# Delta mixer: triangular inverses doubled on compact 64-wide diagonal parts, turned by VectorE, joined by a corner step

**Profile.** The page is one execution under the profiler, slowest core; times in us unless marked ns, Lnnn a source line. Parts: engine busy times, 40 slices in busy tenths (PEclk is TensorE's granted clock), DMA queues, the critical chain, the costliest instruction groups (busy, mean ns, idle before and its releaser), DMA issues.

```text
span 3174.7 us, 50332 instructions
## 1 busy us (share of the span) xinstructions
PE 3083.7 (97%) x21054; PEld 2799.4 (88%) x21054; DVE 2286.7 (72%) x2593; ACT 1675.9 (53%) x1700; POOL 112.7 (4%) x121
## 2 busy tenths in 40 slices
PE   7999999999999999999999999999899999998999
PEld 7999999999999788788888888899789999995899
DVE  7965688847656688889888888689665536447355
ACT  3446444435565677777777777643334314435343
POOL 0004000000040000000000000000000001000000
PEclk8999999989999999999999999999999999998999
DMA  9640387735403499999999999745234544540353
GB/s 362 248 173 1 107 304 302 287 112 182 164 1 107 155 364 368 366 361 373 361 371 368 362 368 369 298 153 182 107 120 177 182 158 166 187 154 11 120 183 122
DMA packets 130026, 703.07 MB, mean 221 GB/s; under 512 B 11184, under 2 KB 15552, under 8 KB 74048
## 3 DMA queue, kind: packets, MB, share of 16 engines
q1 hardware_dynamic: 118816, 650.30, 55.8%
q0 software_dynamic: 6880, 48.24, 3.9%
q10 hardware_dynamic: 4160, 2.12, 0.3%
HBM read 698.50 MB, written 1.07 MB: 220 GB/s over the span
## 4 chain that ended last, share of the span: by engine, by line
PE 90%; DVE 5%; ACT 2%; issue 1%; DMA 1%; POOL 1%; SPq 0%; ACTq 0%; DVEq 0%
PE banks L500 24%; PE banks L501 24%; PE banks L502 24%; PE banks L441 3%; PE banks L621 1%; PE banks L603 1%; DVE ring_low L1327 1%; PE banks L451 1%; PE banks L1071 1%; DMA ring<-in_wall 1%; DVE big L1327 1%; PE banks L496 1%; PE banks L823 1%; PE banks L609 1%; POOL tail L2884 1%
## 5 line engine op out<-in xcount | busy, mean ns | idle before, releaser
L1327 DVE TENSOR_TENSOR ring_low<-ring,parts 128x2048 fp32r<-128x2048 f32 x586 | 1336.1, 2288 | 375.6 <-ACT parts L2374 340.5
L500 PE MATMUL banks<-parts 128*128 128x256 f32 (+1 forms) x3968 | 1240.5, 313 | 14.7 <-DVE tail_parts L1327 6.6
L501 PE MATMUL banks<-tail_parts,parts 128*128 128x256 f32 x3744 | 1061.4, 283 | 0.0
L2374 ACT ACTIVATE parts<-ring 128x2048 fp32r<-128x2048 f32 x250 | 479.1, 1916 | 777.2 <-PE banks L502 732.3
L502 PE MATMUL banks<-parts,ring_low 128*128 128x256 f32 x3072 | 869.4, 283 | 0.0
L500 PEld LDWEIGHTS banks<-parts 128*128 128x128 f32 x3968 | 754.3, 190 | 56.6 <-issue 12.4
L2476 ACT ACTIVATE parts<-ring 128x2048 fp32r<-128x2048 f32 x336 | 644.9, 1920 | 217.2 <-DMA ring<-in_wall 214.5
L501 PEld LDWEIGHTS banks<-tail_parts,parts 128*128 128x128 f32 x3744 | 711.4, 190 | 2.0 <-issue 1.9
L502 PEld LDWEIGHTS banks<-parts,ring_low 128*128 128x128 f32 x3072 | 585.2, 191 | 0.0
L502 PE MATMUL banks<-parts,tail_parts 128*128 128x512 f32 x896 | 352.6, 394 | 0.0
L501 PE MATMUL banks<-ring_low,parts 128*128 128x512 f32 x896 | 352.4, 393 | 0.0
(11 more groups left out here) (441 smaller groups left out, 3385.1 us busy)
## 6 DMA issues: line engine op xcount, KB each, us to landing
ring<-in_wall SPq DMA_DIRECT2D x616, 1024.0 KB, 6.5
big<-in_wall POOLq DMA_DIRECT2D x40, 1024.0 KB, 5.4
big<-in_w_k POOLq DMA_DIRECT2D x1, 2048.0 KB, 8.0
big<-in_w_v POOLq DMA_DIRECT2D x1, 2048.0 KB, 13.3
big<-bias_table ACTq DMA_DIRECT2D x2, 1024.0 KB, 7.9
constants<-in_con SPq DMA_DIRECT2D x1, 1249.5 KB, 9.6
x<-in_x SPq DMA_DIRECT2D x1, 1024.0 KB, 6.8
big<-big POOLq DMA_DIRECT2D x16, 64.0 KB, 4.9
```

Of the source, the lines that this page charges most:

```text
L500: pe.matmul(o, high, in_high, start=start, stop=False, **kw)
L501: pe.matmul(o, high, in_low, start=False, stop=False, **kw)
L1327: return ve.tensor_tensor(out, a, b, op)
L2374: act(parts(w_high(room, n), UNIT), ring[n % RING][:, :], ACT.Copy).then_inc(sem("w_high"), 1)
```

**Starting point.**

- time, median of 3 runs: 3178.85 us (3176.92 to 3179.04)
- profiled execution: 3176.51 us
- its span: 3174.7 us
- TensorE matmuls busy (PE): 3083.7 us, 97%
- TensorE weight loads busy (PEld): 2799.4 us, 88%
- VectorE busy (DVE): 2286.7 us, 72%
- ScalarE busy (ACT): 1675.9 us, 53%
- GpSimd busy (POOL): 112.7 us, 4%

**Computes.**

```python
lmat = jnp.where(strict, beta[..., :, None] * kk * decay, 0.0)
amat = lmat + jnp.eye(DN_CHUNK, dtype=lmat.dtype)
rhs = jnp.concatenate([v * beta[..., None], k * (beta * jnp.exp(g))[..., None]], axis=-1)
sol = lax.linalg.triangular_solve(amat, rhs, left_side=True, lower=True, unit_diagonal=True)
u, w = sol[..., :DV], sol[..., DV:]
qk = jnp.einsum('bnhcd,bnhed->bnhce', q, k) * decay
q_dec = q * jnp.exp(g)[..., None]
```

**Change tried.** Each 128x128 matrix is taken as two diagonal parts of width 64 and one corner of 64x64. The diagonal parts of all 16 matrices lie compactly as 128 partitions by 16 x 64 columns: the upper part on partitions 0 to 63, the lower on 64 to 127. Six levels double the inverses of these parts, in two groups of eight matrices. A level multiplies by the matrix itself (V), masks on VectorE with a negated mask, multiplies again, adds on VectorE, and VectorE turns the sum (in 32x32 blocks). The last level and a corner step fill the 128-wide inverses. Three products (one split in two operations) go from VectorE to GpSimd. The ScalarE copies out of the steps go, and the silu, exp and sigmoid that stood between them now come one after the other. The negated masks are made once, by ScalarE.

TensorE:

```diff
-                for s in range(6):
-                    for q in range(4):
-                        pe.wait_ge(*at("level_mask", 4 * s + q + 1, l, 24))
...
-                        for c in range(4):
-                            mm = pe.matmul(bank[q][:, c * P:(c + 1) * P], block(LTS, q, c), block(SLOT["E"], q, c),
-                                           start=True, stop=True)
...
-                        for c in range(4):
-                            mm = pe.transpose(bank[4 + q % 2][:, c * P:(c + 1) * P], block(SLOT["E"], q, c), ident)
...
-                            mm = pe.matmul(bank[6 + q % 2][:, c * P:(c + 1) * P], inverse_t, u, start=True, stop=True)
+                def squares(b, g, lhs, rhs, halves=(0, 1)):
+                    for c in range(8 * g, 8 * g + 8):
+                        for h in halves:
+                            mm = pe.matmul(bank[b][SQ * h:SQ * h + SQ, c % 8 * SQ:(c % 8 + 1) * SQ], lhs(c, h), rhs(c, h),
+                                           start=True, stop=True)
+                    return mm
...
+                for s in range(LEVELS):
+                    for g in range(2):
+                        if s:
+                            pe.wait_ge(*at("level_f", 2 * (s - 1) + g + 1, l, 2 * LEVELS - 2))
...
+                        squares(V_BANK[g], g, low_of, compact(FC) if s else lambda c, h: level_square(LEVELS, h)).then_inc(sem("level_v"), 1)
+                    for g in range(2 if s else 0):
+                        pe.wait_ge(*at("level_vc", 2 * s + g + 1, l, 2 * LEVELS))
+                        pe.wait_ge(*at("level_e", 2 * (s - 1) + g + 1, l, 2 * LEVELS))
+                        squares(F_BANK[g], g, compact(EC), compact(VC64)).then_inc(sem("level_p"), 1)
+                pe.wait_ge(*at("qk_out", 4, l, 4))
+                for g in range(2):
+                    squares(E_BANK[g], g, compact(VC64), compact(EC), (0,)).then_inc(sem("level_p"), 1)
+                for g in range(2):
+                    pe.wait_ge(*mixer(f"f_low_{'ab'[g]}", l))
+                    for c in range(8 * g, 8 * g + 8):
+                        mm = pe.matmul(bank[LOW_BANK[g]][0:SQ, c % 8 * SQ:(c % 8 + 1) * SQ], big(SLOT["D"] + c * P, SQ, SQ, SQ),
+                                       big(SLOT["F"] + c * P + SQ, SQ, SQ, SQ), start=True, stop=True)
+                    mm.then_inc(sem("corner_p"), 1)
+
+                def corner(g):
...
+                    squares(F_BANK[g], g, compact(EC), compact(NEG64), (0,)).then_inc(sem("corner_p"), 1)
```

VectorE:

```diff
-                for b in range(4):
-                    x = b * 512
-                    lk(tt(chains(SLOT["E"] + x, 4), chains(SLOT["D"] + x, 4), each(CON, CC["level0_lower"], 4), ALU.mult))
...
-                for s in range(6):
-                    for q in range(4):
-                        ve.wait_ge(*at("level_p", 4 * s + q + 1, l, 24))
-                        inverse = big(SLOT["E" if s < 5 else "F"] + q * 512, 512)
-                        tt(inverse, inverse, bank[6 + q % 2][:, :], ALU.subtract).then_inc(sem("level_t"), 1)
...
+                for s in range(LEVELS):
+                    for g in range(2):
+                        ve.wait_ge(*at("level_v", 2 * s + g + 1, l, 2 * LEVELS))
+                        tt(group(VC64, g), in_bank(V_BANK[g]), level_mask(s), ALU.mult).then_inc(sem("level_vc"), 1)
...
+                    for g in range(2 if 0 < s < LEVELS - 1 else 0):
+                        ve.wait_ge(*at("level_p", 2 * (s - 1) + g + 1, l, 2 * LEVELS))
+                        tt(group(FC, g), group(FC, g), in_bank(F_BANK[g]), ALU.add).then_inc(sem("level_f"), 1)
+                        ve.wait_ge(*at("level_f", 2 * s + g + 1, l, 2 * LEVELS - 2))
+                        ve.transpose(big(EC + g * 512, 512), big(FC + g * 512, 512)).then_inc(sem("level_e"), 1)
...
+                    tt(f_half(1, g), group(FC, g, SQ, SQ), in_bank(F_BANK[g], SQ, SQ), ALU.add).then_inc(sem("corner_v"), 1)
...
+                    tt(group(EC, g, 0, SQ), group(EC, g, 0, SQ), in_bank(E_BANK[g], 0, SQ), ALU.add).then_inc(sem("level_e"), 1)
+                tt(f_half(0, 0), group(FC, 0, 0, SQ), in_bank(F_BANK[0], 0, SQ), ALU.add)
+                tt(f_half(0, 1), group(FC, 1, 0, SQ), in_bank(F_BANK[1], 0, SQ), ALU.add).then_inc(sem("corner_v"), 1)
+                ve.wait_ge(*mixer("low_a", l))
+                ve.tensor_scalar(big(NEG64, 512, 0, SQ), bank[LOW_BANK[0]][0:SQ, :], -1.0, None, ALU.mult).then_inc(sem("corner_v"), 1)
```

GpSimd:

```diff
-                for s in range(6):
-                    for q in range(4):
...
-                        po.tensor_tensor(view(BIG, LTS + q * 512, [[P, 4], [1, P]]), view(BIG, SLOT["C"] + q * 512, [[P, 4], [1, P]]),
-                                         view(CON, CC["level"] + (s + 1) * P, [[0, 4], [1, P]]), ALU.mult).then_inc(sem("level_mask"), 1)
+                po.wait_ge(sem("evac"), l * 30 + 36)
+                po.memset(view(BIG, SLOT["F"], [[P, 16], [1, SQ]], SQ, SQ), 0.0).then_inc(mixer("inverse_zero", l)[0], 1)
...
+                lk(po.tensor_scalar(big(SLOT["B"], 2048), big(SLOT["B"], 2048), 0.0, None, ALU.min))
+                b16 = view(BIG, SLOT["B"], [[P, 16], [1, P]])
+                po.tensor_tensor(b16, b16, view(RS, 0, [[0, 16], [1, P]]), ALU.add).then_inc(mixer("u_arg", l)[0], 1)
+                po.wait_ge(*mixer("u_exp", l))
+                lk(po.tensor_tensor(big(SLOT["B"], 2048), big(SLOT["A"], 2048), big(SLOT["B"], 2048), ALU.mult))
+                qv = view(BIG, CONV + P, [[TOK, 8], [1, P]])
+                po.tensor_tensor(qv, qv, view(BIG, EG, [[P, 8], [1, P]]), ALU.mult).then_inc(mixer("q_decayed", l)[0], 1)
```

More of the change, by code:

```diff
@@ L78 @@
 SUMMED = (0, 1, 2, 3, 4, 6, 7, 8, 10, 11)
-MIXER = dict(mixer_v=("a_abs", "gu", "cum_read", "kd_arg", "u_arg", "q_dec", "vnew0", "state", "vt_out", "vnew1", ),
+MIXER = dict(mixer_v=("a_abs", "gu", "cum_read", "kd_arg", "vnew0", "state", "vt_out", "vnew1", ),
              mixer_s=("beta_exp", "a_ln", "decay_exp", "u_exp", "w_neg"),
-             mixer_p=("cum", "vnew_ps", "w_ps", "state_ps", "vt_ps", "vnew_ps1", "stick_ps"))
+             mixer_p=("cum", "vnew_ps", "w_ps", "state_ps", "vt_ps", "vnew_ps1", "stick_ps"),
+             mixer_g=("inverse_zero", "u_arg", "q_decayed"),
+             corner_v=("f_low_a", "f_low_b", "f_high", "neg_a", "corner_a"),
+             corner_s=("neg_b", "corner_b"),
+             corner_p=("low_a", "low_b", "corner_ps_a", "corner_ps_b"))
+LEVELS = 6
+SQ = 64
 UPDATED = (1, 2, 3, 4, 6, 7, 8, 10, 11)
@@ L178, in program @@
         EG, WT, ST = FSB, FGB, HB
-        LTS, UBUF = HB, SLOT["D"]
+        FC, NEG64, EC, VC64 = HB, HB + 1024, SLOT["E"], SLOT["E"] + 1024
+        V_BANK, F_BANK, E_BANK, LOW_BANK = (4, 5), (6, 7), (0, 1), (2, 3)
         OD, OSB = SLOT["E"], SLOT["F"]
@@ L226, in turns, with square, level_square @@
             return [(r + f, "cmp", f) for f in range(2 * (i % 2))] + [(r + 2 * (i % 2) + hh, "head", hh) for hh in range(4)]
+        def square(off, c, h):
+            return big(off + c * SQ, SQ, SQ * h, SQ)
+        def level_square(s, h):
+            return con("level", SQ, s * P, SQ * h, SQ)
         def big(off, width, p0=0, pn=P):
@@ L582, in delta @@
                         mm.then_inc(sem("kk"), 1)
-                for b in range(4):
-                    pe.wait_ge(*at("lmat", b + 1, l, 4))
-                    for c in range(4):
[L586 to L591, removed]
-                for s in range(6):
-                    for q in range(4):
-                        pe.wait_ge(*at("level_mask", 4 * s + q + 1, l, 24))
+                def squares(b, g, lhs, rhs, halves=(0, 1)):
[4 more added lines that the diff above has]
+                    return mm
@@ L597, in delta, with low_of, compact @@
+                def low_of(c, h):
+                    return big(SLOT["D"] + c * P + SQ * h, SQ, SQ * h, SQ)
+                def compact(off):
+                    return lambda c, h: square(off, c, h)
+                for s in range(LEVELS):
+                    for g in range(2):
                         if s:
-                            pe.wait_ge(*at("level_t", 4 * (s - 1) + q + 1, l, 24))
+                            pe.wait_ge(*at("level_f", 2 * (s - 1) + g + 1, l, 2 * LEVELS - 2))
                         else:
-                            pe.wait_ge(*at("level_init", q + 1, l, 4))
@@ L601, in delta @@
-                            pe.wait_ge(*at("qk_out", q + 1, l, 4))
-                        for c in range(4):
-                            mm = pe.matmul(bank[q][:, c * P:(c + 1) * P], block(LTS, q, c), block(SLOT["E"], q, c),
-                                           start=True, stop=True)
[L605 to L608, removed]
-                            mm = pe.transpose(bank[4 + q % 2][:, c * P:(c + 1) * P], block(SLOT["E"], q, c), ident)
@@ L610, in delta @@
-                        mm.then_inc(sem("level_turned"), 1)
-                    for q in range(4):
[L612 to L620, removed]
```

(102 more changed lines are left out.)

**Effect.** The edit saved 1.7% of the run time.

The kernel became faster, and by more than forecast: 3124.76 us (3123.62 to 3126.13) against 3178.53 us for the kernel before, a ratio of 0.9833 (95% interval 0.9818 to 0.9849).

What follows compares the result with a forecast made beforehand. Bound by the mixers' chain of waits, mostly TensorE: 31 (five steps) + 13 (last step, corner) + 3 (GpSimd) = 47 us a layer for 61 to 62, saving about 15 each, 30 in all: 3149 us, 8 in 10 between 3131 and 3169.

Steps and rivals of the forecast that it cites:

- A layer spends 61 us in the inverses: Delta mixers of two layers: some 61 us each, GpSimd's masks then TensorE, nothing else filling it; shortening them shortens the kernel equally.
- Five steps at 6.2 us are 31: Doubling steps of a layer's mixer: the first five at 6.2 us each, 31 us, where a step took 9.11 us.
- The price of a single 64-column pass: TensorE in the steps: about 0.06 us per 64-column pass, so 128 passes about 7.5 us one by one.
- The overlap of the two halves: TensorE products on upper and lower 64 rows seem to overlap, leaving 5 to 6 us of TensorE a step.
- The last step and the corner about 13 us: End of a layer's mixer: last step with half products, seven VectorE operations and the corner, about 13 us.
- VectorE's four products at 0.69 us and two turns: VectorE per step: four products at 0.69 us, two turns estimated at 0.6 us; about 4 us, hidden in part.
- GpSimd's contention: First steps: the three moved products slow VectorE's SBUF-to-SBUF operations from 0.69 to 1.75 us, 3 to 4 us more.
- The way to the other side: Mixer steps at clock 0.50: 10 us or more each, a layer 65 us, kernel about 3186 us; chance of slower 0.07.
- The sign named beforehand: Short, dependent matmuls in the steps let the clock fall to 0.50, as one-column products just before this stage did.

**Why the change gained more than forecast.**

The main cause of the measured outcome is that the inverses' steps became half as long: 4.58 us in place of 9.11 us, five times a layer, in a stretch that became 24 to 25 us shorter in each of the two layers. The runs part this. With only the turning moved to VectorE, at width 128, a step took 7.79 us and the kernel gained 9 us, although its clock was at 0.50 for 10 us a layer. With the 64-wide form, but the products on the upper and on the lower 64 rows of the array issued apart and a late start for GpSimd's products, a step took 6.03 us at the full clock. With the two halves side by side, as the change has them, it takes 4.58 us. Of those 4.58 us, 3.3 are VectorE's and 1.17 are one product on TensorE; the other products hide. Beside the steps, the masks on GpSimd that held the first step back for 8.06 us (9.77 us in layer 1) are gone.

In layer 1 the stage between the last product of the keys (kk) and the first stick-breaking product took 66.2 us before. It takes 45.4 us in the 64-wide form with the halves apart and the late start, 36.0 us with the halves side by side and the late start, and 41.0 us in the change as it stands. The first part, 20.8 us, is the larger. It holds the smaller products, the turning on VectorE and the masks' 9.77 us together; how it divides among them was not measured, and no run kept the 128-wide form with the masks on VectorE. The side-by-side products give the next 9.4 us or more, and some 5 us are given back to GpSimd's products.

What the prediction said, point by point:

- A layer spends 61 us in the inverses, and a shorter mixer shortens the kernel by as much: right. The two stretches gave 49.5 us of the 50.4 us between the profiled spans.
- "Five steps at 6.2 us are 31", with 3 us for GpSimd: this is the step that failed. The first five levels took 270.60 - 244.63 = 26.0 us in layer 0, stalls included, and an undisturbed level 4.58 us. The price of a single 64-column pass was right: forecast 0.06 us, measured 0.058 us where passes ran on one part of the array alone (29 in 1.69 us). Two things were not. The overlap of the two halves was taken as about a third, from 12 passes that took 0.92 us and not 1.42, which gave 5 to 6 us of TensorE a step. Side by side a further pass cost 0.029 us, half, and TensorE is busy for 4.23 us of a level. And part of VectorE's time was added on top: in fact all of TensorE's products but one of 1.17 us hide under VectorE's 3.3 us and under each other.
- "The last step and the corner about 13 us": about 10.3 us (from 270.60 to 284.68, less the 3.79 us of the turns of k and v that lie in between). Over the whole stage some 36 us were measured against 47 forecast.
- VectorE's four products at 0.69 us and two turns at an estimated 0.6 us, "about 4 us, hidden in part": the sizes were nearly right (0.69 and 0.71 us), but only the second mask hides. With each turn done twice, a level grew by 1.49 us for 1.42 us of turns.
- GpSimd's contention, "3 to 4 us more": the wait had the right size, by another path. Not several operations a little, but one addition with both inputs in SBUF grew from 0.69 to 3.67 us (layer 1: 4.56 us), 3.0 and 3.9 us more. What was left out is the clock that fell behind it. With GpSimd's products started later the kernel took 3116.46 us, 8 us less, and the stage became shorter by 4.2 and 5.0 us in the two layers.
- The way to the other side, "the clock falls to 0.50": it happened, for about 7 us a layer. It did not last, since the paired products were followed by the full clock. It was no idle threat: with the halves issued apart the clock stayed at 0.50 through all levels, a level took 10.72 us and the kernel 3198.23 us, slower than before the change. The sign named beforehand, short dependent matmuls, was not enough by itself: with GpSimd's products started later the same matmuls kept the clock at 1.00.
- Moving three products to GpSimd: 5.8 us of VectorE a layer left the loop, a wait and a slow stretch came. With the products back on VectorE the kernel took 3129.64 us. As the change has it the move is worth at most some 5 us of the 54 us; with the late start it is worth 13 us (3129.64 against 3116.46 us).

**What to carry to other kernels.**

When a chain of small dependent products sets the time, cost a level as a loop: write down which operations wait for each other, sum those, and let the rest hide; the busy share of an engine does not tell which it is. Issue 64-row products in pairs on different rows and columns of the array, alternating one by one: the order of two loops decided here between 4.58 and 6.03 us a level, and between 3125 and 3198 us in the kernel as it stood. And when work goes to GpSimd, look for the VectorE operations with two inputs in SBUF that run beside it, above all short ones on the path, and start the moved work where none is due.

**What the runs showed of the hardware.**

GpSimd's operation on 2048 columns held a VectorE operation with two SBUF inputs until it ended, at both sizes that ran beside it: 128x512 took 2.84 to 4.56 us in place of 0.69 us, 128x16 took 2.84 us in place of 0.17 us. VectorE's turns (0.71 us) and its products with one input in PSUM (0.69 us) were not held. The Trainium skill ("VectorE: DVE Perf Modes", section "Two Vector instructions with no wait between them") says that the second SBUF input is read through an interface shared with GpSimd; the trace agrees.

Products of 64x64 on different rows and columns of the array overlapped by half when they alternated one by one: 0.029 us for each further pass, against 0.058 us where passes followed each other on one part, and 0.047 us on average where the half changed after every 16 passes. The Trainium skill ("TensorE: Matmul & The Clock Gate", "Part 3: Packing small matmuls — row/col tiling") describes such overlap and gives larger factors for other shapes; no run here tried those.

The clock fell to 0.50 in or shortly after idle times of TensorE of 2.2 to 4.5 us, and twice of 1.1 us (once with only the turning moved, once with the halves apart and GpSimd's products later); with each turn done twice it fell once more in layer 1, where no idle time was longer than 0.92 us, and not in layer 0 under the same idle times. It did not fall after another of 1.1 us, nor in the kernel before after one of 1.8 us. So the length of a single idle time does not tell by itself whether the clock falls. Under paired products it came back 3.5 to 10.7 us after its fall. Under unpaired products it did not come back in more than 50 us, though the profile shows TensorE busy throughout; where it was at 1.00 already, in layer 1 of the run with GpSimd's products later, it stayed there under the same unpaired products for 37 us. The Trainium skill (same page, "Part 1: The HAM clock gate") has it that activity gives the full clock back; the trace of the run with the halves apart has 0.50 in windows in which it shows TensorE busy throughout, so the profile's busy share does not tell it. Which property of the unpaired products held it back was not tried.
